# Turned sums of the experts between the last expert's gate products

## What was changed

The transposes of the sums become a function of the token tile. The first two tiles are turned behind chunk 3 of the last pass's gate products, the third behind chunk 5. VectorE's additions of these sums to `h` now stand ahead of the last pass's clip in its program, and the last turned product follows the gate products directly on TensorE.

```diff
             k = PAIRS - 1
             step(2 * k + 1, 2 * k, 2 * k - 1, 1, k, k - 1)
-            def last_pair(c):
-                if c == 1:
-                    scatter(pe, PAIRS - 1, LAST)
-
-            down(pe, LAST - 1, None, 1, where=lambda part: (part, NEXP - 1))
-            gate_up(pe, LAST, None, 0, None, last_pair, lambda part: (2 + part, NEXP - 1 if part < 2 else NEXP - 2))
-            pe.wait_ge(S["added"], 4 * PAIRS + 1)
-            for i in range(NT):
+            def turn_sums(i):
                 r = ROWS[i]
-                if i == 1:
-                    turn_product(pe, LAST)
                 for half in range(2):
                     if i == 2:
                         pe.wait_ge(f_added, half + 1)
                     for k in range(4):
                         mm = nc.tensor.transpose(banks[0:r, (BS, BX, BS)[i] + half, P * k:P * k + P], acc[:, 4 * half + k, P * i:P * i + r], ident)
                     mm.then_inc(f_turned, 1)
+
+            def last_pair(c):
+                if c == 1:
+                    scatter(pe, PAIRS - 1, LAST)
+                if c == 3:
+                    pe.wait_ge(S["added"], 4 * PAIRS + 1)
+                    turn_sums(0)
+                    turn_sums(1)
+                if c == 5:
+                    turn_sums(2)
+
+            down(pe, LAST - 1, None, 1, where=lambda part: (part, NEXP - 1))
+            gate_up(pe, LAST, None, 0, None, last_pair, lambda part: (2 + part, NEXP - 1 if part < 2 else NEXP - 2))
+            turn_product(pe, LAST)
             pe.wait_ge(S["atkept"], PASSES)
             pe.wait_ge(f_added, 4)
             spread(pe, PAIRS, PASSES)
...
             add(dve, PAIRS - 1)
-            clip_product(dve, LAST)
-            product(dve, LAST)
             for i in range(NT):
                 r = ROWS[i]
                 for half in range(2):
                     dve.wait_ge(f_turned, 2 * i + half + 1)
                     v = h[0:r, i, 512 * half:512 * half + 512]
                     nc.vector.tensor_tensor(v, banks[0:r, (BS, BX, BS)[i] + half, :], v, ALU.add).then_inc(f_added, 1)
+            clip_product(dve, LAST)
+            product(dve, LAST)
             select_by_slot(dve, PAIRS, slot_of[:, PAIRS:PAIRS + 1])
```

## What the kernel has to compute

```python
def expert_block(args):
    tok, e = args
    h = xn[tok] @ w_gu[e] + b_gu[e]
    gate = jnp.minimum(h[:, :D_FF], SWIGLU_LIMIT)
    up = jnp.clip(h[:, D_FF:], -SWIGLU_LIMIT, SWIGLU_LIMIT)
    return ((up + 1.0) * gate * jax.nn.sigmoid(SWIGLU_ALPHA * gate)) @ w_down[e] + b_down[e]

y = lax.map(expert_block, (slot_tok.reshape(n_blocks, MOE_BLOCK), block_e))
out = jnp.zeros_like(x).at[slot_tok].add(y.reshape(cap, -1) * slot_gate[:, None])
return x + out
```

## Baseline

| what | value |
|---|---|
| median of three runs | 1314.13 us (1309.93 to 1316.31) |
| profiled execution: its own time | 1312.89 us |
| profiled execution: its span | 1311.0 us |
| PE busy | 1236.8 us, 94% |
| DVE busy | 352.0 us, 27% |
| ACT busy | 220.9 us, 17% |
| mean granted TensorE clock | 0.992 |
| HBM | 354 GB/s over the span |

### Its profile

How to read it: one execution, slowest core, us unless ns; L and a number is a source line. 1 busy time by engine, 2 the same in 40 slices (tenths; PEclk the granted TensorE clock), 3 DMA queues, 4 the chain that set the end, 5 groups by cost and what they waited for, 6 DMA issues and landing times.

```text
span 1311.0 us, 17094 instructions
## 1 busy us (share of the span) xinstructions
PE 1236.8 (94%) x6632; PEld 576.1 (44%) x6632; DVE 352.0 (27%) x889; ACT 220.9 (17%) x479; POOL 16.7 (1%) x27
## 2 busy tenths in 40 slices
PE   7999999999999999989898989999999998988997
PEld 3556778866533343323233333434434342332332
DVE  2552455416542211112121211122112121211113
ACT  2123234300421111111111111101111111111110
POOL 0000000001100000000000000000000000000000
PEclk9999999999999999999999999999999999999999
DMA  9784642488379999999999999989999999999994
GB/s 334 177 253 145 216 138 76 102 284 304 128 316 429 427 427 429 429 428 429 428 428 429 428 428 426 428 354 392 429 429 427 429 428 429 428 429 427 428 428 173
DMA packets 76531, 462.15 MB, mean 353 GB/s; under 512 B 19282, under 2 KB 34370, under 8 KB 51650
## 3 DMA queue, kind: packets, MB, share of 16 engines
q1 hardware_dynamic: 71874, 460.42, 86.7%
q10 hardware_dynamic: 4608, 1.05, 0.5%
HBM read 458.48 MB, written 5.07 MB: 354 GB/s over the span
## 4 chain that ended last, share of the span: by engine, by line
PE 61%; DMA 35%; ACT 2%; DVE 1%; issue 1%; SPq 0%; DVEq 0%; ACTq 0%
DMA arena<-w_down 35%; PE banks L1174 14%; PE banks L1247 13%; PE banks L2057 6%; PE banks L585 4%; PE banks L527 2%; PE banks L763 2%; PE banks L1368 2%; PE banks L1204 2%; PE banks L1148 2%; PE banks L1108 1%; PE banks L2076 1%; PE banks L544 1%; PE banks L639 1%; PE banks L652 1%; PE banks L1130 1%
## 5 line engine op out<-in xcount | busy, mean ns | idle before, releaser
L1174 PE MATMUL banks<-arena 128*64 128x512 f32 x1984 | 443.6, 597 | 26.2 <-DMA arena<-w_gu 26.2
L1174 PEld LDWEIGHTS banks<-arena 128*64 128x64 f32 x1984 | 138.8, 137 | 301.8 <-issue 242.0
L1247 PE MATMUL banks<-arena 128*64 128x512 f32 x1056 | 238.0, 598 | 12.9 <-DMA arena<-w_down 12.9
L1304 DVE TENSOR_SCALAR arena<-banks 128x512 f32<-128x512 f32 x33 | 22.8, 692 | 474.0 <-PE banks L1174 445.5
L1247 PEld LDWEIGHTS banks<-arena 128*64 128x64 f32 x1056 | 74.2, 138 | 158.2 <-issue 123.8
L1277 ACT ACTIVATE arena<-arena 128x512 f32<-128x512 f32 x33 | 20.8, 630 | 545.9 <-DVE arena L1304 545.9
L1330 DVE TENSOR_TENSOR arena<-banks,arena 128x528 f32<-128x528 f32 x64 | 45.3, 708 | 179.8 <-PE banks L1148 179.8
L2057 PE MATMUL banks<-arena 128*128 128x512 f32 (+1 forms) x192 | 79.4, 572 | 0.0
L585 PE MATMUL banks<-arena 128*128 128x264 f32 x256 | 61.0, 392 | 0.5 <-ACT arena L804 0.5
L1148 PE MATMUL banks<-arena 128*128 128x264 f32 x256 | 61.2, 392 | 0.0
L1273 ACT COPY arena<-banks 128x512 f32<-128x512 f32 x33 | 19.3, 585 | 221.3 <-PE banks L1130 221.3
(11 more groups left out here) (349 smaller groups left out, 924.7 us busy)
## 6 DMA issues: line engine op xcount, KB each, us to landing
arena<-w_gu SPq DMA_DIRECT2D x128, 2048.0 KB, 23.9
arena<-w_down SPq DMA_DIRECT2D x64, 2048.0 KB, 24.7
arena<-w_in SPq DMA_DIRECT2D x8, 2048.0 KB, 11.1
arena<-cache_moba_k SPq DMA_DIRECT2D x16, 256.0 KB, 2.8
arena<-cache_moba_v SPq DMA_DIRECT2D x16, 256.0 KB, 2.8
arena<-w_out SPq DMA_DIRECT2D x2, 2048.0 KB, 13.8
arena<-w_in SPq DMA_DIRECT2D x2, 1024.0 KB, 9.4
arena<-cmp_w_k SPq DMA_DIRECT2D x1, 2048.0 KB, 10.7
```

Source lines behind the costliest of these rows:

```text
L1174: mm = nc.tensor.matmul(banks[64 * x:64 * x + 64, BG + b, :], xgT[:, c % 4, 64 * (c // 4):64 * (c // 4) + 64], w[:, D * b + 512 * x:D * b ...
L1247: mm = nc.tensor.matmul(banks[64 * x:64 * x + 64, BY, :], product[:, c, 64 * part:64 * part + 64], w[:, 512 * x:512 * x + 512], start=Fals ...
```

## Forecast, written ahead of the run

A serial chain in the last 40 us was taken to set the end: 3.0 - 2.16, some 0.9 us later, plus 0.7 for the clock, about 1.5 us in sum. Predicted 1315.5 us, range 1311 to 1319.5.

## Measured

Change in run time: +0.22%.

| what | before | after |
|---|---|---|
| median of 20 runs | 1314.24 us (1309.72 to 1317.10) | 1317.64 us (1314.28 to 1319.24) |
| ratio after to before | | 1.0022, 95% interval 1.0014 to 1.0030 |
| profiled execution: its own time | 1312.89 us | 1314.87 us |
| profiled execution: its span | 1311.0 us | 1313.0 us |
| PE busy | 1236.8 us | 1236.4 us |

The kernel became slower by 0.22%, 2.9 us (1.8 to 3.9) by the ratio; the two medians lie 3.4 us apart. The same 17,094 instructions run, so no sum over the span tells what happened. The chain of waits does. Here is that of the changed kernel, from the last gate products to the last addition (start us, us, what); it answers to the earlier trace rows.

What follows compares the result with a forecast made beforehand.

Steps and rivals of the forecast that it cites:

- 3.0 us of transposes: Last pass's gate products: all 24 transposes stand between products that run without a break, so the clip starts 3.0 us later.
- 2.16 us given back: From turned product to down products: 3.79 us becomes 0.63 for the copy plus 1.00 for spread and bias, gaining 2.16.
- 0.7 us for the clock: Down products: after a longer idle time, 2.85 us, TensorE's slow stretch falls on them, costing an estimated 0.7 us.

## Looking back

### Why the prediction was right, and what its terms measured

The forecast was a small loss within half a per cent: about 1.5 us, from 3.0 us of transposes among the gate products, 2.16 us given back behind the turned product, and 0.7 us more for the clock. Measured were 2.9 us (1.8 to 3.9). The direction and the mechanism held; the size was too small. The 1.5 us lie just below the measured interval, and the stated range, from 3 us faster to 5 us slower, would have held no loss at all as well, so that the time fell into it says little. In the two profiled executions each of the three terms came out on the side of a larger loss: 3.17, 1.94 and 1.06 us.

**The main cause is the place.** 24 transposes moved from a stretch where TensorE waited, or where they covered another wait, into one where it hardly waits. Before, eight of them filled the wait for VectorE's clip and product, and sixteen covered the 0.63 us copy of the turned product. Among the gate products they cover only a wait of 0.25 us for the last weights and the new start behind it. With the wait for the clip filled by unused products in both programs, and the granted clock at 1.00 in both traces, the part from the start of the last gate products to the clip is 2.69 us longer with the change (21.08 against 18.39) and the part from the turned product to the down products 1.18 us shorter (1.40 against 2.58): 1.51 us of loss. The medians of these two kernels, 1315.03 and 1313.52 us on one chip, lie as far apart (the means 1.4 us, with an interval from about 0 to 2.8). With all 24 transposes put into the wait for the clip, the part up to the clip was back at 18.37 us and nothing else differed from the changed kernel with its wait filled: 2.71 us less in the traces. That kernel took 1313.64 us against 1314.58 of before (ratio 0.9996, 0.9985 to 1.0007), so the loss was gone. With eight of them put back there, the part up to the clip was 0.87 us shorter.

**The 3.0 us of transposes.** From the end of the last two-pass scatter to the clip the chain grew by 3.17 us: 1.90 for sixteen transposes, 0.97 for eight, and 0.3 in the gate products, which came in three pieces in place of one. With the sums left out it fell by only 2.69, as without the transposes TensorE waits for the last weights. The prediction had all the weights in and the gate products run without a break. Its row shows no transfers only from 1291.40 on; in the same trace transfers ran at 393 to 459 GB/s up to 1288. That one trace of before shows no such wait because its last gate products had begun late, behind down products of the pass before that ran partly at half clock, a granted clock of 0.50.

**The 2.16 us given back.** This term was wrong in kind: it counted the 3.79 us from the turned product to the down products of before as work of which 2.16 goes away, and about 1.2 us of the 3.79 was half clock. With the wait filled and the clock at 1.00 the same stretch took 2.58 us (1.75 for the sixteen transposes), so the move really gives back 1.18. In the changed kernel's trace the half clock falls on the down products instead.

**The 0.7 us for the clock.** The down products took 8.09 us in place of 7.04, 1.05 more. From the start of the last gate products to the last addition, the changed kernel took 41.40 us in its trace and 39.76 with the idle time filled: the half clock cost it 1.64 us. For the kernel before the same difference is 1.34 us (39.59 - 38.25), where the 39.59 is an estimate that takes the part up to the clip, 18.39 us, from another trace. So in the traces the clock adds only 0.3 us to the loss of 1.51; it moved, as the prediction said, but it had been paid for before as well.

**What stays open.** The traces explain 1.8 of 2.9 us, just the lower end of the interval, and the share of the clock in the rest is not settled. Each trace is one execution: that of the changed kernel was the third fastest of its 20 runs, 2.8 us below their median. The clock differs from one to the next: in the program with the sums left out the same idle time of 2.9 us was followed by twice as long a half clock. By the ratios of the runs, each against the kernel before in its own set of runs, filling the wait gives the changed kernel about 2.0 us (1.0022 to 1.0007) and the kernel before 0.7 (0.9995). By these the clock would be 1.3 us of the loss and not 0.3, but each ratio is uncertain by more than 1 us, too much to decide it.

The Trainium skill, "TensorE: Matmul & The Clock Gate", section "Part 1: The HAM clock gate", says that the clock stands at 1.2 GHz after idleness and at 2.4 GHz in sustained work. The traces agree on the two levels (0.50 and 1.00), and on idleness ahead of the lower one (1.88 us before, 2.90 us with the change).

### What to carry to other kernels

Before small work is moved off the end of a kernel, ask in which stretch its engine waits; work put into that wait cost nothing here, and moved among back-to-back products it cost nearly its full time (2.69 us for 24 transposes of 2.87), though it looked less in the way there. Price what a stretch gives back at the clock at which it would run, since a slow clock that follows an idle time need not go with the work on which it happened to fall: here it fell on the next. Two kernels with the idle time filled by unused products separate the place from the clock. One trace of each is not enough to price the clock: look at the mean granted clock of every run too.

### What the runs showed of the hardware

- An idle time of TensorE of 1.88 us (the kernel before, and the first tile put back into the wait) or 2.90 us (the changed kernel, and that without the sums) was followed by a granted clock of 0.50 in all four traces; in the three traces with the wait filled by products the clock stayed at 1.00. The half clock came late: in the kernel before at 1290.0, 1.3 us after work had resumed, and it lasted to 1293.4.
- An idle time does not bring it every time. A wait of 1.76 us in the pass before the last stands in all eight traces; only in that of the kernel before was it followed by half clock (1259.2 to 1262.7 us), in which the down products of that pass took 8.56 us.
- With the 2.9 us wait filled by 24 transposes alone the granted clock stayed at 1.00 in the trace, through down products of 6.90 us. The Trainium skill, "TensorE: Matmul & The Clock Gate", section "Part 4: PE-mode transpose", says that the full clock does not engage for transposes. This one trace has it kept through them, but the 12 runs of that kernel show hardly less half clock than those of the kernel before (22.3 us, standard error 0.5, against 23.2, 0.6), so whether transposes keep it is open; whether they would raise it no run here shows.
- Over the runs, twice (1 - mean granted clock) times the span gives the time at half clock in the whole execution: 23.7 us (standard error 1.0) for the changed kernel, 19.0 (1.4) with six and 19.9 (1.2) with three unused products in its wait. Without the sums it was 27.8 (1.4), where the kernel before has 23.2 (0.6) on the same chip: leaving work out made the clock worse. For the kernel before, two products in the wait show no clear fall (21.2, 1.0, against 21.8, 0.9, on the same chip).
